# Forget gates, the turn table, loop operands, the closing of sums and the row schedule in a hybrid attention, state-space and expert layer

**Profiler page.** How to read it: one execution, slowest core, us unless ns; L and a number is a source line. 1 busy time by engine, 2 the same in 40 slices (tenths; PEclk the granted TensorE clock), 3 DMA queues, 4 the chain that set the end, 5 groups by cost and what they waited for, 6 DMA issues and landing times.

```text
span 1750.3 us, 20535 instructions
## 1 busy us (share of the span) xinstructions
PE 1628.2 (93%) x6606; PEld 1164.6 (67%) x6606; DVE 1179.1 (67%) x2614; ACT 342.2 (20%) x783; POOL 919.0 (53%) x1129
## 2 busy tenths in 40 slices
PE   7989999998998989988799999999999999999996
PEld 6667876885777758867266666566666666666663
DVE  4366432887985558799766767676666666666666
ACT  3144411213443112288000000001000000000001
POOL 5976400687996246700755545454554555445443
PEclk9989999999999989999899999999999999999998
DMA  6312263446555974300999999999999999999997
GB/s 231 108 56 78 64 216 126 149 138 246 182 181 197 349 236 133 97 0 0 376 409 409 409 409 409 408 397 409 408 409 407 409 409 406 409 408 402 410 408 280
DMA packets 139100, 489.48 MB, mean 280 GB/s; under 512 B 16496, under 2 KB 17008, under 8 KB 138880
## 3 DMA queue, kind: packets, MB, share of 16 engines
q0 software_dynamic: 73728, 268.47, 39.6%
q1 hardware_dynamic: 65280, 219.85, 34.2%
HBM read 483.53 MB, written 4.72 MB: 279 GB/s over the span
## 4 chain that ended last, share of the span: by engine, by line
DMA 42%; PE 22%; POOL 15%; DVE 12%; issue 6%; ACT 2%; DVEq 0%; SPq 0%; POOLq 0%; ACTq 0%
DMA ring<-in_expert_v,chosen 24%; DMA ring<-in_expert_rows,chosen 17%; PE pair L697 11%; POOL ring L663 5%; DVE ring L1373 3%; PE pair L709 3%; DVE ring L1370 3%; PE pair L971 2%; PE pair L887 2%; DVE temp L1582 1%; POOL gate_all L608 1%; PE pair L743 1%; PE pair L915 1%; POOL gate_all L577 1%; POOL gate_all L574 1%
## 5 line engine op out<-in xcount | busy, mean ns | idle before, releaser
L958 PE MATMUL pair<-temp,hnT 128*128 128x512 f32 x984 | 450.0, 601 | 24.9 <-DVE hnT L1249 18.8
L663 POOL DMA_INDIRECT ring<-in_expert_rows,chosen x256 | 288.1, 1126 | 331.1 <-DVE ring L1370 286.2
L1373 DVE SCALAR_TENSOR_TENSOR ring<-ring,chosen 128x1024 f32<-128x1024 f32 x256 | 329.0, 1285 | 154.3 <-DMA ring<-in_expert_v,chosen 152.0
L949 PE MATMUL pair<-hnT,temp 128*128 128x256 f32 x1904 | 430.4, 380 | 0.0
L949 PEld LDWEIGHTS pair<-hnT,temp 128*128 128x128 f32 x1904 | 362.7, 191 | 99.0 <-issue 56.5
L1370 DVE SCALAR_TENSOR_TENSOR ring<-ring 128x1024 f32<-128x1024 f32 x256 | 320.2, 1261 | 143.9 <-DMA ring<-in_expert_rows,chosen 143.1
L663 POOL DMA_INDIRECT ring<-in_expert_v,chosen x256 | 266.0, 1039 | 253.5 <-DVE ring L1373 229.6
L958 PEld LDWEIGHTS pair<-temp,hnT 128*128 128x128 f32 x984 | 186.0, 192 | 223.5 <-issue 211.1
L1223 ACT ACTIVATE hnT<-pair 128x256 f32<-128x256 f32 x119 | 45.6, 383 | 815.0 <-PE pair L949 815.0
L697 PE MATMUL pair<-hnT,gate_all 128*128 128x256 f32 x656 | 149.3, 385 | 1.4 <-issue 1.4
L697 PEld LDWEIGHTS pair<-hnT,gate_all 128*128 128x128 f32 x656 | 124.9, 194 | 17.9 <-issue 1.7
(11 more groups left out here) (287 smaller groups left out, 2011.1 us busy)
## 6 DMA issues: line engine op xcount, KB each, us to landing
temp<-in_expert_v SPq DMA_DIRECT2D x128, 512.0 KB, 6.7
temp<-in_expert_u SPq DMA_DIRECT2D x119, 512.0 KB, 6.8
gate_all<-in_w_query SPq DMA_DIRECT2D x27, 512.0 KB, 3.6
ring<-in_w_g SPq DMA_DIRECT2D x16, 512.0 KB, 3.5
gate_all<-in_w_g SPq DMA_DIRECT2D x11, 512.0 KB, 4.7
gate_all<-in_expert_u SPq DMA_DIRECT2D x9, 512.0 KB, 3.5
ring<-in_w_u SPq DMA_DIRECT2D x8, 512.0 KB, 4.5
ring<-in_w_out SPq DMA_DIRECT2D x8, 512.0 KB, 4.7
```

The lines of the kernel that those rows point to most:

```text
L663: pool.indirect_dma_start(out=gathered[:, g % SLOTS, :], out_offset=None, in_=(expert_rows, expert_v_rows)[part], in_offset=bass.IndirectO ...
L949: mm = pe.matmul(u_out[n % 2], u_in[:, n % 2, c * P:(c + 1) * P], hnT[:, c, FIRST[1]:L], start=(c == 0), stop=(c == DC - 1))
L958: mm = pe.matmul(pairs[i][:, b * 512:(b + 1) * 512], weighed[n][:, i * P:(i + 1) * P], v_in[:, n % 2, b * 512:(b + 1) * 512], start=False, ...
L1373: dve.scalar_tensor_tensor(out=fin, in0=slot, scalar=wsel[:, at:at + 1], in1=fin, op0=ALU.mult, op1=ALU.add).then_inc(row_done, 1)
```

**Starting point.**

| what | value |
|---|---|
| time, median of 3 runs (lowest to highest) | 1754.34 us (1751.45 to 1756.23) |
| time of the profiled execution | 1752.16 us |
| its span | 1750.3 us |
| TensorE busy with matmuls | 1628.2 us (93%) |
| VectorE busy | 1179.1 us (67%) |
| GpSimd busy | 919.0 us (53%) |
| ScalarE busy | 342.2 us (20%) |
| DMA traffic | 489.48 MB, mean 280 GB/s |

**Computes.**

```python
hn = _rmsnorm(h, mix_norm_g[layer])
proj = hn @ w_in
q, k, v, f, u, gate = jnp.split(proj, SPLIT_IDX, axis=-1)
log_f = jax.nn.log_sigmoid((f + b_forget).astype(jnp.float32))
# attention: softmax(q k / 8 + cum[t] - cum[s]) v, with cum = cumsum(log_f)
# state space: x_t = abar * x_{t-1} + bbar u_t (complex, 64 states a group), y = Re(C x) + D u
merged = g[:, :, 0, :] * branch_att + g[:, :, 1, :] * branch_ssm
h = h + merged @ w_out
hn = _rmsnorm(h, ffn_norm_g[layer])
...
best, pos = lax.top_k(cand, PEER_TOPK)
idx = e1 * N_KEYS + e2
gate = jax.nn.softmax(best, axis=-1)
u_sel = expert_u[idx]
act = jax.nn.gelu(jnp.einsum('bqhkd,bqd->bqhk', u_sel, xb))
w = gate * act
return jnp.einsum('bqhk,bqhkd->bqd', w, expert_v[idx])
...
h = _rmsnorm(h, out_norm_g)
```

**Change tried.** Five edits. The forget gates' matmuls and their exponential and logarithm stand ahead of the keys' and queries' projections (of the keys' last two evacuations, on ScalarE). The doubling of the table from 128 to 256 columns is done by VectorE, after the gates' chain; GpSimd goes on with the turns and the last 16 columns, and waits for VectorE before it goes on to the carry. The first heads and input chunks of each loop are set before the values are evacuated. The sums of the sweep are closed by the last step's matmuls, one tile after the other, instead of by 16 matmuls with zeros, and the two tiles' residual sums stand ahead of the second row tile's end on VectorE. The rows are due by step 125 (counted from 0), the 126th of 128, instead of the last one.

```diff
 def rows_by(n):
-    return EARLY + (n + 1) * LATE // P
+    return EARLY + min(LATE, (n + 1) * LATE // (P - 2))
...
-    order += [((kind, 0, c), None) for kind in "kq" for c in range(AC)] + [(("f", 0), None), (("vm", 0), None), (("v", 0), None)]
+    order += [(("f", 0), None)] + [((kind, 0, c), None) for kind in "kq" for c in range(AC)]
+    order += [(("vm", 0), None), (("v", 0), None)]
...
-                for a in range(0, NT, per):
+                for a in range(0, NT if m < P else 0, per):
...
+                if n == P // 2:
+                    pool.engine_nop().then_inc(half_table_ready, 1)
                 n *= 2
                 lvl += 1
             pool.memset(t1, 0.0).then_inc(table_ready, 1)
+            pool.wait_ge(table_rest_ready, 1)
...
-            for kind in "kq":
-                for c in range(AC):
-                    inputs(kind, 0, c)
             pe.wait_ge(loaded, 16 * SMALL_LOADS)
...
             mm.then_inc(full_sem(("f", 0)), 1)
+            for kind in "kq":
+                for c in range(AC):
+                    inputs(kind, 0, c)
             value_rows(0)
...
-                                       v_in[:, n % 2, b * 512:(b + 1) * 512], start=False, stop=False,
+                                       v_in[:, n % 2, b * 512:(b + 1) * 512], start=False, stop=(n == P - 1),
                                        skip_group_check=True)
-                mm.then_inc(v_product, 1)
-
-            open_and_close(True)
+                    if n == P - 1:
+                        mm.then_inc(acc_ready, 1)
+                if n < P - 1:
+                    mm.then_inc(v_product, 1)
+
+            open_sums()
...
-            open_and_close(False).then_inc(acc_ready, 1)
...
-            for c in range(AC):
-                evac_k(0, c)
-            for c in range(AC):
-                evac_q(0, c)
+            evac_k(0, 0)
+            evac_k(0, 1)
             ac.wait_ge(f_shifted, 1)
             chain(ac.activation(fgate[0:HEADS, 1, :], fgate[0:HEADS, 1, :], ACT.Exp))
             ac.activation(fgate[0:HEADS, 1, :], fgate[0:HEADS, 1, :], ACT.Ln, bias=1.0).then_inc(f_logged, 1)
+            evac_k(0, 2)
+            evac_k(0, 3)
+            for c in range(AC):
+                evac_q(0, c)
+            first_operands(0)
             evac(("vm", 0), vm[0:META, :], (0, AW), rows=META)
             evac_v(0)
             mixer(0)
...
+            first_operands(1)
             evac_v(1)
             mixer(1)
...
+            dve.wait_ge(half_table_ready, 1)
+            scratch = temp[:, D:2 * D].rearrange("p (a b) -> p a b", b=P)
+            for a in range(0, NT, SLOT // P):
...
+                chain(mul(dst_c, src_c, bc))
+                chain(mul(scratch, src_s, bs))
+                chain(dve.tensor_tensor(dst_c, dst_c, scratch, ALU.subtract))
+                chain(mul(dst_s, src_s, bc))
+                chain(mul(scratch, src_c, bs))
+                chain(dve.tensor_tensor(dst_s, dst_s, scratch, ALU.add))
+            dve.engine_nop().then_inc(table_rest_ready, 1)
             dve.wait_ge(table_ready, 1)
...
-            final(1, fin)
-            dve.wait_ge(acc_ready, 1)
             ends = ((2, xrow), (3, u_in[:, 0, :]))
             for i, h in ends:
+                dve.wait_ge(acc_ready, i - 1)
                 add_residual(i, h, pairs[i - 2])
+            final(1, fin)
             for i, h in ends:
                 final(i, h)
```

More of the change, by code:

```diff
@@ L321, in hybrid_program @@
             sem("dt_ready"), sem("mag_ready"), sem("adt_ready"), sem("angle_ready"), sem("sincos_ready"))
+        half_table_ready, table_rest_ready = sem("half_table_ready"), sem("table_rest_ready")
         table_ready, turn_ready = sem("table_ready"), sem("turn_ready")
@@ L936, in _, with open_sums @@
                 pe.wait_ge(psum_drained[p], held[p])
-            def open_and_close(start):
+            def open_sums():
                 for p in range(2):
                     for b in range(8):
-                        mm = pe.matmul(pairs[p][:, b * P:(b + 1) * P], zerob[:], zerob[:], start=start,
-                                       stop=not start, skip_group_check=True)
-                return mm
+                        pe.matmul(pairs[p][:, b * P:(b + 1) * P], zerob[:], zerob[:], start=True, stop=False,
+                                  skip_group_check=True)
             def u_part(n):
@@ L1030, in set_b_chunk, with first_operands @@
                 ac.activation(b_chunk[q, i % 4], bT[q, :, i // 4, :], ACT.Copy).then_inc(b_chunk_ready, 1)
-            def mixer(hf):
+            def first_operands(hf):
                 for c in range(AC):
@@ L1041, in mixer @@
                     set_b_chunk(i)
+            def mixer(hf):
                 for i in range(NT + 1):
@@ L1559, in find_lists @@
                     dve.tensor_copy(picked[:, 2], by_token).then_inc(chosen_ready, 1)
+            dve.wait_ge(half_table_ready, 1)
+            scratch = temp[:, D:2 * D].rearrange("p (a b) -> p a b", b=P)
+            for a in range(0, NT, SLOT // P):
+                b = a + SLOT // P
+                bc = small[:, 30, a:b].unsqueeze(2).to_broadcast([P, b - a, P])
+                bs = small[:, 31, a:b].unsqueeze(2).to_broadcast([P, b - a, P])
+                src_c, src_s = ecos[:, a:b, 0:P], esin[:, a:b, 0:P]
+                dst_c, dst_s = ecos[:, a:b, P:2 * P], esin[:, a:b, P:2 * P]
+                chain(mul(dst_c, src_c, bc))
[5 more added lines that the diff above has]
+            dve.engine_nop().then_inc(table_rest_ready, 1)
             dve.wait_ge(table_ready, 1)
```

**After the run.** The kernel needs nearly the same time, 0.15% less.

The kernel after takes 1751.0 us (median of 20 runs, 1745.36 to 1754.06), the kernel before beside it 1753.03 us (20 runs, 1750.46 to 1756.23). The ratio is 0.9985 with a 95% interval of 0.9978 to 0.9992: by the ratio about 2.6 us, or 0.15%, are won, 1.4 to 3.9 us by its interval. The profiled execution of after took 1745.36 us, with a span of 1743.3 us. It was the shortest of the 20, so its lead of 7 us over the profiled execution of before must not be taken for the gain of the kernel. What it can show is where the time lies.

What follows compares the result with a forecast made beforehand. The prediction saw the time set by the way into the first loop and the sweep's end, with the sweep held by both DMA and TensorE. It summed 3.6 + 7 - 3 = 7.6 us to 1747 us, between 1741.5 and 1751.5 us.

Steps and rivals of the forecast that it cites:

- the likeliest case: Whole kernel: faster by over 0.3%, given a chance of 0.69; within 0.3% had 0.26, slower 0.05.
- The way into the loop: Before the first loop: gates first and table operations hidden bring the first row maximum from 98.02 to about 94.4 us, 3.6 won.
- this lead arrives whole at the sweep: From first loop to sweep: the 3.6 us won should arrive whole, as everything behind hangs on that loop.
- The tail: After TensorE's last product: about 9 us remain, with the row tile finished earlier; unchanged otherwise, the end comes 7 us earlier.
- The stretching of the sweep by the earlier deadline: In the sweep: rows 1.6% faster stretch the first 126 steps, leaving two dense steps with idle DMA; 3 us taken back.
- The strongest way to the other side: Loop lead lost in later DMA waits, and deadline pushing TensorE's last product back 9 us instead of 3; about 1756 us.

**Why the prediction was right in its direction and wrong in its size.**

The forecast was 1747 us (1741.5 to 1751.5), with faster by over 0.3% as the likeliest case. The time came to 1751.0 us, inside the range near its upper end, and the gain is 0.15%: the likeliest case did not come.

The main cause of the measured outcome: the edits at the way into the first loop win some 5 us, and the edits at the end of the sweep win nothing in sum, because the rows' earlier deadline puts TensorE's last product 6 to 8 us further behind the sweep's first one, which is as much as the shorter tail gives. In three traces of kernels with the old deadline the last product ended 898.4 to 899.8 us behind the first, in three with the new one 905.4 to 907.2 us. The times say the same, less sharply. With the edits at the way in alone the kernel took 1748.73 us, against 1753.82 us of the kernel before. The whole change took 1750.41 us beside them, and the whole change with the old deadline 1747.51 us. So the deadline cost 2.9 us there, with intervals that just meet. What the rest of the end's edits brought, 1.2 us by the medians, can't be told from zero. The deadline put alone into the kernel before changed the time by 0.7 us (ratio 1.0007, 0.9996 to 1.0017), as it also took the row tile's end out of the way there.

Point by point:

- The way into the loop, 3.6 us forecast. The first row maximum came 4.9 us earlier (98.02 to 93.14 us), released by TensorE instead of GpSimd's table, and VectorE's 12 table operations were hidden from 66.6 to 83.7 us, as was said. The gain of these edits alone was 5.4 us, by the ratio (interval 3.5 to 7.4). The mechanism was right. The size was somewhat low, since the row maximum followed TensorE's start by 1.6 us and not by the 2.9 us of before: the 2.9 us had been read where TensorE's granted clock was 0.50, behind an idle time of 3.19 us, and after the change, behind 1.42 us, the clock stayed at 1.00. In the five traces of kernels with these edits the first row maximum came at 93.1 to 95.0 us.
- That this lead arrives whole at the sweep. The medians of the time bear it out, as the edits at the way in alone won about as much at the end as at the first row maximum. In the five traces, against the one of before, the lead at the sweep's start was 1.2 to 7.0 us, since what lies between differs by a few us between executions of the same code: up to the second output product the kernel before and its variant with the deadline alone do the same work, and reached it at 605.5 and 608.2 us.
- The tail, 7 us forecast. From TensorE's last product to the end of the span it went from 15.8 to 8.7 us, 7.1 us. The size was right, but this gain can't be had apart from the next term: with the new order of the end and the old deadline the span ended 12.7 us behind the last product, as the last row then ends behind the last product.
- The stretching of the sweep by the earlier deadline, for which the forecast took 3 us back without working it out. This is the step that failed: the term was less than half of what it measured. The last product moved from 899.0 us behind the sweep's first to 906.2 and 907.2 us in two traces of the change, so 7 to 8 us, and by 6.4 us when only the deadline was changed. That is the whole tail gain. The sum of the forecast with the measured terms is 5 for the way in, 7 for the tail and 7 to 8 taken back, 4 to 5 us in all. The measured gain was 2.1 to 5.1 us by its interval beside the other runs (ratio 0.9979, 0.9971 to 0.9988), and 1.4 to 3.9 us in the 20 runs of the result, so this sum may still be a little high.

Why 7 us: before, the last product ended 2.7 us ahead of the last row (1734.46 and 1737.17 us); with the earlier deadline the second products of the last two steps, 7.1 us, start behind the last row, and the last one ends 7.7 us behind it (1734.65 and 1726.94 us). They start 0.6 us behind it; in the second trace it is 2.1 us, as TensorE is then still at the first product of the last step. That is 10.4 us to the wrong side. The last row itself comes only 3.3 us earlier, counted from the sweep's first product (901.7 to 898.4 us), although the blocks of two steps are 2.1 MB, 5.1 us at 409 GB/s. By the windows only about 1.5 MB are moved after DMA stops being full (203 GB/s for 5 us, then 66 GB/s for 8 us), 3.8 us at 409 GB/s by this estimate. 10.4 less 3.3 gives 7.1 us. When six steps were left over instead of two, the kernel took 17.6 us more, 4.4 us a step, close to an estimate from TensorE's 6.9 us a step less the 2.6 us that DMA needs for the 1.05 MB of a step's two blocks at 408 GB/s.

The strongest way to the other side was named rightly: it had the deadline push the last product back by 9 us instead of 3. It was about 7, and only the other half of that story, a lead at the loop lost again, did not come.

In stretches of 200 us of the sweep, from 1000 to 1600 us, DMA moved 405 to 409 GB/s, with one core at work. The Trainium skill, in "DMA: Bandwidth & Descriptors", section "Specifications", lists a ceiling of 435 GB/s for the fabric and about 358 GB/s per core for the memory (HBM). The traces here lie between the two: they are above the figure per core, and the measurement decides.

**What to carry to other kernels.**

Where a stretch is held by DMA and TensorE at once, work that only uses one of them must not be left over at its end: a deadline that takes the DMA-heavy part ahead buys a short tail and pays with uncovered steps of the other part, here 4.4 us for each of four steps more. Before moving a deadline, read which of the two chains ends last and by how much; here the rows ended only 2.7 us after the products, and the deadline moved the products by 7. And a lead won early is worth its length at the end only if every stage between waits for the one before, and one trace can't tell that when executions differ by as much as the lead. The clock belongs to the price of a wait, too: a time read behind an idle stretch of TensorE (here 2.15 us for four matmuls) need not hold when the wait is gone (1.16 us).

**What the runs showed of the hardware.**

VectorE and GpSimd held each other up while VectorE's table operations read two operands from SBUF. In the kernel before, with VectorE waiting, GpSimd's small table operations ran like this (timeline: start, length, engine, line, operation):

```profile
92.61 0.22 POOL L581 TENSOR_TENSOR gate_all<-gate_all 128x16 f32<-128x16 f32 x1
...
93.50 0.62 POOL L572 TENSOR_TENSOR gate_all<-gate_all 128x256 f32<-128x256 f32 x1
```

and in the second trace of the kernel after, beside VectorE's table operations, the same kinds of operation, and VectorE's own, like this:

```profile
70.45 1.22 DVE L1261 TENSOR_TENSOR gate_all<-gate_all 128x1024 f32<-128x1024 f32 x1
...
70.58 1.18 POOL L584 TENSOR_TENSOR gate_all<-gate_all 128x16 f32<-128x16 f32 x1
...
74.75 1.48 POOL L575 TENSOR_TENSOR gate_all<-gate_all 128x256 f32<-128x256 f32 x1
...
79.02 1.52 DVE L1261 TENSOR_TENSOR gate_all<-gate_all 128x1024 f32<-128x1024 f32 x1
```

A GpSimd operation on 16 columns took 1.18 instead of 0.22 us, one on 256 columns 1.48 instead of 0.62 us. VectorE's own operations on 1024 columns took 1.22 us beside the small ones and 1.52 us beside the larger ones. In this change it cost nothing, since VectorE was done at 84 us and GpSimd's table at 85 us, and the loop began at 91.5 us. The Trainium skill, in "SBUF — State Buffer", section "Who interferes with whom", says that a VectorE instruction with two inputs in SBUF contends with a GpSimd instruction that reads SBUF; the traces agree with that, with the numbers above.

Operations of VectorE with one operand were longer beside GpSimd's large ones, too. In the same trace, the gates' chain has two casts of the same shape:

```profile
59.80 1.95 DVE L1360 CAST gate_all<-gate_all 8x528 bf16<-8x528 f32 x1
...
64.58 0.42 DVE L1362 CAST gate_all<-gate_all 8x528 bf16<-8x528 f32 x1
```

The first one, while GpSimd worked on 1024 columns, took 1.95 us, the second, beside operations on 16 columns, 0.42 us.

The other thing was the scatter between executions: two traces of the same kernel, with equal marks up to 252.3 us and sweeps equal to about 1 us, lay 5.0 us apart in span, and 3.9 us of it were there when the sweep began. In the second loop VectorE's row products took 1415 ns in the one and 1477 ns in the other (mean of 45). What sets which of the two an execution gets was not tried and stays open.
